# Hybrid output chunks over all 256 tokens, an inverse turned from its copy, and five steps in another order

**Trace summary.** One profiled execution on the slowest core, in us unless ns is written; L12 is line 12 of the kernel. 1 busy time (PEld: TensorE's weight loads), 2 busy tenths in 40 slices (PEclk: granted clock), 3 DMA queues, 4 the chain that ended last, 5 costly groups with the idle time before them and its releaser, 6 DMA issues.

```text
span 1013.1 us, 19786 instructions
## 1 busy us (share of the span) xinstructions
PE 996.4 (98%) x8318; PEld 976.6 (96%) x8318; DVE 621.3 (61%) x649; ACT 476.7 (47%) x525; POOL 70.3 (7%) x63
## 2 busy tenths in 40 slices
PE   9999999999999999999999999999999999999997
PEld 8999999989999999999999999999998999999996
DVE  6655555789754386555548655555789476545553
ACT  7544343654543265343446543443647274443442
POOL 0101010100000001010010101010100001010100
PEclk9999999999999999999999999999999999999999
DMA  8765656543332156656555655657451255555651
GB/s 288 251 207 167 206 180 196 165 152 100 123 124 66 63 183 196 203 190 191 198 198 163 220 186 189 205 167 234 157 180 43 84 167 179 196 198 181 200 186 42
DMA packets 136307, 172.80 MB, mean 171 GB/s; under 512 B 4309, under 2 KB 123850, under 8 KB 136266
## 3 DMA queue, kind: packets, MB, share of 16 engines
q1 hardware_dynamic: 135792, 171.63, 51.9%
q10 hardware_dynamic: 474, 0.58, 0.2%
HBM read 171.15 MB, written 1.05 MB: 170 GB/s over the span
## 4 chain that ended last, share of the span: by engine, by line
PE 91%; DVE 5%; ACT 2%; issue 1%; DMA 0%; DVEq 0%; POOLq 0%; POOL 0%; SPq 0%; ACTq 0%
PE bank L358 25%; PE bank L359 25%; PE bank L363 25%; PE bank L699 6%; PE bank L1490 2%; DVE w_lo L329 1%; ACT w_hi L317 1%; PE bank L934 1%; PE bank L918 1%; PE bank L929 1%; DVE work L1333 1%; DMA work<-in_x 0%; PE bank L1550 0%; PE bank L1581 0%; PE bank L1580 0%
## 5 line engine op out<-in xcount | busy, mean ns | idle before, releaser
L329 DVE TENSOR_TENSOR w_lo<-raw,w_hi 128x2048 fp32r<-128x2048 f32 x152 | 349.8, 2301 | 187.7 <-ACT w_hi L317 187.7
L358 PE MATMUL bank<-h_hi_rest,w_hi 128*128 128x256 f32 x1428 | 394.1, 278 | 0.4 <-DVE h_lo_rest L479 0.4
L359 PE MATMUL bank<-h_lo_rest,w_hi 128*128 128x256 f32 x1428 | 392.8, 277 | 0.0
L363 PE MATMUL bank<-h_hi_rest,w_lo 128*128 128x256 f32 x1428 | 385.2, 277 | 0.0
L317 ACT ACTIVATE w_hi<-raw 128x2048 fp32r<-128x2048 f32 x159 | 303.0, 1910 | 150.0 <-PE bank L363 139.6
L358 PEld LDWEIGHTS bank<-h_hi_rest,w_hi 128*128 128x128 f32 x1428 | 268.3, 188 | 1.2 <-DVE h_lo_rest L479 1.0
L359 PEld LDWEIGHTS bank<-h_lo_rest,w_hi 128*128 128x128 f32 x1428 | 268.2, 188 | 0.0
L363 PEld LDWEIGHTS bank<-h_hi_rest,w_lo 128*128 128x128 f32 x1428 | 264.0, 188 | 0.0
L358 PE MATMUL bank<-act_hi,w_hi 128*128 128x256 f32 x480 | 132.6, 276 | 0.0
L359 PE MATMUL bank<-act_lo,w_hi 128*128 128x256 f32 x480 | 132.6, 276 | 0.0
L363 PE MATMUL bank<-act_hi,w_lo 128*128 128x256 f32 x480 | 132.6, 276 | 0.0
(11 more groups left out here) (284 smaller groups left out, 1264.8 us busy)
## 6 DMA issues: line engine op xcount, KB each, us to landing
raw<-in_ffn_w_up SPq DMA_DIRECT2D x44, 1024.0 KB, 5.3
raw<-in_ffn_w_down SPq DMA_DIRECT2D x44, 1024.0 KB, 4.9
raw<-in_ffn_w_gate SPq DMA_DIRECT2D x43, 1024.0 KB, 5.4
raw<-in_hyb_w_in SPq DMA_DIRECT2D x14, 1024.0 KB, 5.4
raw<-in_swa_w_qkv SPq DMA_DIRECT2D x6, 1024.0 KB, 5.2
raw<-in_hyb_w_out SPq DMA_DIRECT2D x4, 1024.0 KB, 5.1
raw<-in_swa_w_o SPq DMA_DIRECT2D x4, 1024.0 KB, 5.2
raw<-in_ffn_w_gate SPq DMA_DIRECT2D x2, 512.0 KB, 6.9
```

The lines of the kernel that those rows point to most:

```text
L329: nc.vector.tensor_tensor(w_lo[slot(ch)][:], raw[:, slot(ch), :], w_hi[slot(ch)][:].bitcast(F32), ALU.subtract).then_inc(lo_split, 1)
L358: nc.tensor.matmul(out_ap, w_hi[s][:, wcols], mv_hi, start=start, stop=False, skip_group_check=True)
L359: i = nc.tensor.matmul(out_ap, w_hi[s][:, wcols], mv_lo, start=False, stop=False, skip_group_check=True)
L363: return nc.tensor.matmul(out_ap, w_lo[s][:, wcols], mv_hi, start=False, stop=stop, skip_group_check=True)
```

**Old kernel.**

| | us |
|---|---|
| median of 3 runs | 1016.62 (1014.83 to 1018.36) |
| the profiled execution | 1014.88 |
| its span, first to last instruction | 1013.1 |
| PE busy | 996.4 (98%) |
| DVE busy | 621.3 (61%) |
| ACT busy | 476.7 (47%) |
| POOL busy | 70.3 (7%) |
| DMA queue with the weights (q1) | 51.9% of 16 engines' span |

**Reference program.**

```python
for li in range(DEPTH):
    x = x + 0.5 * swiglu(rmsnorm(x, ffn1_norm[li]), ffn1_w_gate[li], ffn1_w_up[li], ffn1_w_down[li])
    h = rmsnorm(x, mix_norm[li])
    if li % 2 == 0:
        x = x + hybrid_gdn_shortconv(h, ...)      # [DeltaNet heads | gated conv] @ w_out
    else:
        x = x + sliding_window_attention(h, ...)  # 16 heads, 4 kv heads, window 128, sinks
    x = x + 0.5 * swiglu(rmsnorm(x, ffn2_norm[li]), ffn2_w_gate[li], ffn2_w_up[li], ffn2_w_down[li])
return rmsnorm(x, final_norm)
```

```python
m = jnp.einsum("bhncd,bhnsd->bhncs", k_beta, k) * decay
sol = lax.linalg.triangular_solve(m, rhs, left_side=True, lower=True, unit_diagonal=True)
```

**Patch.**

- Hybrid output chunks 0 to 2: the head tiles are multiplied for all 256 tokens at once, after both halves of m_lo.
- Inverse: the transpose is no longer accumulated (L908 and L934 go); in "left n" for n from 2 and in "last_left" PE turns the copied inverse (`turn_inverse`), and ACT copies it behind the left product (`copy_turned`).
- `norm_rstd` stands ahead of the split of c + 4 in all stages (before: in FFN 0 and the attention only).
- Behind a mixer the high half of c + 1 stands ahead of the last square.
- Hybrid, DVE: the low half of chunk c + 5 moves behind the evacuation of chunk 3, and that of c + 7 behind the phases of chunk 4.
- Attention, PE: the first scores move into the middle of chunk 4. DVE: reductions in the order 1, 0; the copy of turned probabilities waits for the turn itself and not for ACT's copy, and the one of group 1 stands between the reductions of group 2; the divisors are a step of their own; the low half of c + 6 moves behind the softmax step of chunk 4.
- End: the mean square of a token block is made in two fused steps, the first of which needs only the first half. Start: 7 warm-up matmuls for 4 ahead of the turns of x.

```diff
@@ -453,7 +453,7 @@
-        def norm_scalar(act_e, n, before_pair=None):
+        def norm_scalar(act_e, n, before_pair=None, before_last_square=None):
@@ -469,6 +469,8 @@
                 i.then_inc(h_hi_ready, 1)
+                if before_last_square is not None and j == PAIRS - 1:
+                    before_last_square()
                 square(j)
@@ -903,10 +905,13 @@
                     i.then_inc(inverse_added, 1)
+            def turn_inverse():
                 for b in range(TB):
                     for h in range(HEADS):
-                        mm(head(ACC[b], h), ident, one(inv_t, b, h), start=(h == 0), stop=False,
-                           skip_group_check=True)
+                        i = nc.tensor.transpose(head(ACC[b], h), one(inv, b, h), ident)
+                    i.then_inc(inverse_t_added, 1)
             if name[:4] == "left":
@@ -918,6 +923,8 @@
                     i.then_inc(left_done, 1)
+                if n > 1:
+                    turn_inverse()
             if name[:5] == "right":
@@ -929,11 +936,6 @@
                     i.then_inc(inverse_added, 1)
-                for b in range(TB):
-                    for h in range(HEADS):
-                        i = mm(head(ACC[b], h), one(prod, b, h), one(inv_t, b, h), start=False, stop=False,
-                               skip_group_check=True)
-                    i.then_inc(inverse_t_added, 1)
             if name == "last_left":
@@ -1175,19 +1178,25 @@
                     a(by_pair(inv, b), bank_pair(ACC[2 + b]), ACT.Copy).then_inc(inverse_copied, 1)
-                for b in range(TB if n else 0):
+            def copy_turned(n):
+                for b in range(TB):
                     act_e.wait_ge(inverse_t_added, TB * (n - 1) + b + 1)
                     a(by_pair(inv_t, b), bank_pair(ACC[b]), ACT.Copy).then_inc(inverse_t_copied, 1)
             if name[:4] == "left":
...
                     a(by_pair(prod, b), bank_pair((AUX, AUX2)[b]), ACT.Copy).then_inc(left_copied, 1)
+                if n > 1:
+                    copy_turned(n - 1)
             if name == "last_left":
...
                         .then_inc(left_copied, 1)
+                copy_turned(N_LEVEL - 1)
             if name == "last_right":
@@ -1235,14 +1244,14 @@
-            def out_part(j, tiles, fts, opens, toks=slice(0, SEQ), part=None):
+            def out_part(j, tiles, fts, opens, part=None):
                 ch = (first["hyb_out"] + j, 0)
...
                     for kt in tiles:
-                        i = product(HYB_BANKS[j][:, ft * SEQ + toks.start:ft * SEQ + toks.stop], slot(ch),
-                                    slice(kt * CW + ft * P, kt * CW + (ft + 1) * P), m_hi[:, kt, toks],
-                                    m_lo[:, kt, toks], start=(opens and ft == 0 and kt == tiles[0]), part=part)
+                        i = product(HYB_BANKS[j][:, ft * SEQ:(ft + 1) * SEQ], slot(ch),
+                                    slice(kt * CW + ft * P, kt * CW + (ft + 1) * P), m_hi[:, kt, :],
+                                    m_lo[:, kt, :], start=(opens and ft == 0 and kt == tiles[0]), part=part)
                 return i
@@ -1258,13 +1267,9 @@
             out_part(2, conv_tiles, [1], False)
-            toks = [slice(b * P, (b + 1) * P) for b in range(TB)]
-            pe.wait_ge(o_split, 1)
-            for j in range(RING):
-                out_part(j, head_tiles, range(HG), False, toks[0])
             pe.wait_ge(o_split, TB)
             for j in range(RING):
-                out_part(j, head_tiles, range(HG), False, toks[1]).then_inc(w_used, 1)
+                out_part(j, head_tiles, range(HG), False).then_inc(w_used, 1)
             out_part(RING, conv_tiles + head_tiles, range(HG), True, part=0)
@@ -1347,10 +1352,12 @@
                          conv_in[kind][:, span] if kind in conv_in else sc_tmp[m % 2][:])
+                if m == 3:
+                    split_lo(dve, (c + 2 + RING, 0))
+                for x in HYB_PLAN.get((m, 1), []):
+                    hyb_vector_phase(dve, x)
                 if m == 4:
                     split_lo(dve, (c + m + RING, 0))
-                for x in HYB_PLAN.get((m, 1), []):
-                    hyb_vector_phase(dve, x)
                 if kind in conv_in:
@@ -1374,7 +1381,7 @@
                                     ALU.subtract).then_inc(conv_split, 1)
-                if m not in (0, 4):
+                if m not in (0, 2, 4):
                     split_lo(dve, (c + m + RING, 0))
@@ -1615,8 +1622,7 @@
             turn_q(0)
-            scores(0)
-            token_chunk(4, lambda: turn_q(1))
+            token_chunk(4, lambda: (scores(0), turn_q(1)))
             scores(1)
@@ -1742,7 +1748,7 @@
-            def soft(g, divide=None):
+            def soft(g, divide=None, copy=None):
@@ -1757,8 +1763,10 @@
                 dve.wait_ge(scores_read, g + 1)
-                for b in range(TB):
+                for b in (1, 0):
                     i = v.tensor_reduce(stat(A_MAX, g, b), score_part(g, b), AX.X, ALU.max)
+                    if copy is not None and b:
+                        copy(g - 1)
                 i.then_inc(vector_step, 1)
@@ -1772,8 +1780,13 @@
             def copy_probs(g):
-                dve.wait_ge(prob_copied, 2 * g + 1)
+                dve.wait_ge(probs_transposed, g + 1)
+                if g >= 2:
+                    dve.wait_ge(values_summed, g - 1)
                 v.tensor_copy(prob_t[g % 2][:, 1024:1536], ACC[2][:]).then_inc(prob_copied, 1)
+            def divisors(g):
+                dve.wait_ge(probs_ready, g + 1)
                 v.tensor_tensor(stat(A_DEN, g), stat(A_DEN, g), stat(A_SUM, g), ALU.add) \
@@ -1815,20 +1828,24 @@
                     copy_probs(0)
+                    divisors(0)
+                    split_lo(dve, (c + 3 + RING, 0))
                 if m == 5:
-                    soft(2, norm_o)
-                if m in (1, 2, 3):
+                    soft(2, norm_o, copy_probs)
+                if m in (1, 2):
                     split_lo(dve, (c + m + RING, 0))
-            copy_probs(1)
+            divisors(1)
             lo_o(0)
...
             copy_probs(2)
+            divisors(2)
             lo_o(1)
...
             copy_probs(3)
+            divisors(3)
             lo_o(2)
@@ -1927,19 +1944,14 @@
                 else:
-                    norm_scalar(act_e, n, (lambda j: j < 2 and split_hi(act_e, (c - 1 + j, 0))) if mixed else None)
-                    if mixed:
-                        split_hi(act_e, (c + 1, 0))
+                    norm_scalar(act_e, n, (lambda j: j < 2 and split_hi(act_e, (c - 1 + j, 0))) if mixed else None,
+                                (lambda: split_hi(act_e, (c + 1, 0))) if mixed else None)
                     split_hi(act_e, (c + 2, 0))
...
                     keep_x(act_e, j)
-                if n == 0 or kind == "swa":
-                    norm_rstd(act_e, n)
-                    split_hi(act_e, (c + 4, 0))
-                else:
-                    split_hi(act_e, (c + 4, 0))
-                    norm_rstd(act_e, n)
+                norm_rstd(act_e, n)
+                split_hi(act_e, (c + 4, 0))
                 load_table(ACT.Silu)
@@ -2003,12 +2015,13 @@
             for b in range(TB):
-                dve.wait_ge(fin_sq, 2 * b + 2)
-                nc.vector.tensor_tensor(fin_v[:, b:b + 1], fin_ss[:, b, 0:1], fin_ss[:, b, 1:2], ALU.add) \
+                dve.wait_ge(fin_sq, 2 * b + 1)
+                nc.vector.tensor_scalar(fin_v[:, b:b + 1], fin_ss[:, b, 0:1], 1.0 / D, EPS, ALU.mult, ALU.add) \
                   .then_inc(fin_sum, 1)
                 dve.wait_ge(fin_sum, b + 1)
-                nc.vector.tensor_scalar(fin_v[:, b:b + 1], fin_v[:, b:b + 1], 1.0 / D, EPS, ALU.mult, ALU.add) \
-                  .then_inc(fin_var, 1)
+                dve.wait_ge(fin_sq, 2 * b + 2)
+                nc.vector.scalar_tensor_tensor(out=fin_v[:, b:b + 1], in0=fin_ss[:, b, 1:2], scalar=1.0 / D,
+                                               in1=fin_v[:, b:b + 1], op0=ALU.mult, op1=ALU.add).then_inc(fin_var, 1)
                 dve.wait_ge(fin_rstd, b + 1)
@@ -2029,7 +2042,7 @@
               .then_inc(vec_turned, 1)
-            warm(4)
+            warm(7)
             for j in range(PAIRS):
```

**Outcome.** Change in run time: -1.8%.

The changed kernel takes **997.42 us** (median of 4 runs, 997.20 to 998.98); the kernel before, run beside it, 1015.73 (4 runs, 1014.62 to 1018.36). The ratio is 0.9824, 95% interval 0.9811 to 0.9837: faster by 1.8%. The forecast was 1000.2, range 996.5 to 1004.5. The profiled execution took 997.20 us (span 995.4, where before had 1013.1), so 17.7 us are to be found where 16.4 were forecast. The time lies nearer to rival (b)'s 997.0 than to the forecast; part 4, further down, says how much of (b) came true.

A forecast was written before the change was run, and what follows sets the result against it. PE, busy for 996.4 of 1013.1 us, was taken as the bound. Gains 6.7 + 6.0 + 3.5 - 0.5 + 0.6 + 0.2 - 0.1 = 16.4 came off 1016.6, giving 1000.2 us, range 996.5 to 1004.5.

The forecast's parts named there:

- rival (b): FFNs and attention: the late silu costs nothing and the attention keeps its 1.6 us; 997.0 us, chance 0.16.
- part 4: FFNs, root before split: silu 1.9 us later, PE waits in FFN 1 and 2; with the high-half move, -0.5 us together.
- Part 1: Output chunks' head tiles: 72 matmuls of 256 columns for 144 of 128, less a 0.95 us wait; gain 6.7 us.
- the m_lo row: Profile row at the head tiles: second m_lo runs 340.94 to 341.63, read as a new PE wait of 0.95 us.
- the rule set against it: Skill's rule, N / 2.4 GHz plus about 2.5 ns start to start: head tiles 8.0 us before, 7.9 after, losing 0.95.
- Part 2: Inverse: products costing 10.74 us replaced by turns costing 4.75, the copy's wait hidden by order; gain 6.0 us.
- Rival (c): Inverse: turns let TensorE's clock fall, making the kernel slower, up to 55 us more, 1055; chance 0.02.
- Part 3: Start of the hybrid mixer: root first and DVE's w_lo reordered, removing PE waits up to the first inverse; gain 3.5 us.
- Rival (a): Hybrid mixer, attention, FFN 3: DVE eats the gain through new waits, 4.5 us lost; 1004.7 us, chance 0.17.
- Part 5: FFN 1 and 3, high half ahead of last square: first w_lo wait goes; PE wins 0.5 and 1.28 us.
- Part 6: Attention: first scores inside chunk 4 and DVE reordered, w_lo then bounding the third output chunk; gain 0.6 us.
- Part 7: Ends: one small DVE step leaves the last path, +0.2 us; three more warm-up matmuls at the start, -0.1 us.

The follow-up runs named there:

- halves: The changed kernel with the head tiles of the output chunks again in two token halves of 128 columns; 1005.11 us.
- columns: The changed kernel plus seven groups of 16 matmuls behind its last product; 128 moving columns took 0.108 us with 128 weight columns, 0.061 with 64.
- inverse_products: The changed kernel with the turned inverse again made by products (eight by the identity, second product of five levels) and no turns; 1003.69 us.
- ffn_root_late: The changed kernel with the root, in FFNs after the first, again behind the high half of the first down chunk on ScalarE; 996.39 us.
- warm_four: The changed kernel with four warm-up matmuls ahead of the turns of x for seven; 999.05 us.

**Why the prediction was right, point by point.**

The mixer's gain is measured here from place to place on PE: 3.28 us from the norm to the start of the inverse, 6.18 from there to the end of the conv tiles, 6.75 from there to the end of the head tiles, and 0.63 from there to FFN 1's sum of squares. That is the stage's 16.84.

**Part 1** (6.7): right, 6.75, and 6.76 by halves. The wait is 1.0 from start to start, as the m_lo row said. The row was also the better guide than the rule set against it, for the reason that columns shows.

**Part 2** (6.0): right, 6.2 against the kernel before and 6.0 by inverse_products. Eight turns cost 0.87 and the last eight 1.02, where 0.95 was taken. The copy's cover held. Rival (c) asked whether turns let the clock fall: it did not fall in the inverse in any of the twelve profiled executions with the turns. It fell at another place, one that is in both kernels.

**Part 3** (3.5): right, 3.3. DVE's chain ended at 236.56 where 236.7 was forecast and PE came at 237.10; the two slacks of 0.2 to 0.5 held. The term that was mis-sized is the wait for the decay sums, 0.7 from start to start for 0.3. Rival (a) fell: it was the one cause that could have cost several us, and the walk of DVE's times excluded it rightly.

**Part 5** (0.5 in FFN 1, 1.28 in FFN 3): right. The first w_lo no longer holds PE up, and PE then waits 1.1 us from start to start for the sum of squares, as VectorE is the later one there; what is left by then is the 0.63 above. In FFN 3 the 1.28 went in full.

**Part 4: the step that failed.** The late silu was to make PE wait 1.45 us in FFN 1 and 0.8 in FFN 2. PE came to the first down chunk 0.95 us behind its last product in FFN 1 and 0.24 in FFN 2, where 0.11 is the usual distance. In the stages it cost 0.9 and 0.3: six other kernels with this edit have 182.15 to 182.17 and 178.74 to 178.76, ffn_root_late 181.24 and 178.47. The forecast moved the whole chain from silu to act_lo by 1.9 us and kept its length, with the 2.16 us of silu_r from the kernel before in it. But a late silu meets less of the w_lo beside it, silu_r takes 1.36, and of the 1.9 us only 1.1 arrive. So rival (b), no price for the late silu, was about half right: 1.2 us of the 2.25 were paid. Its other half, an attention that keeps its 1.6, did not come.

**Part 6** (0.6): right, 0.7, though the stage alone seems to say more. Of its 2.18 us, 1.28 belong to part 5. Of the other 0.9, some is pace. The windows go from the start of one product ahead of FFN 3's norm to the start of the same other one, 96 products on, in the kernel before, in warm_four and in the changed kernel:

```profile
810.07:821.35 11.28, 11.28 (x98) 11.28 (x97) 9.49 (x15) 7.84 (x12) 0.00 (x0) 1.00 0.30 95
```
```profile
795.77:807.06 11.29, 11.29 (x99) 11.29 (x97) 9.49 (x15) 7.83 (x12) 0.00 (x0) 1.00 0.29 95
```
```profile
793.95:804.90 10.95, 10.95 (x99) 10.95 (x97) 9.24 (x15) 7.68 (x11) 0.00 (x0) 1.00 0.31 98
```

The changed kernel's products have the faster pace there, and gave back 0.25 us of it as a longer wait for h_lo_rest (0.64 for 0.39). warm_four has the changed kernel's attention and the pace of the kernel before: its 99.79 is 1.98 less than 101.77, and 0.70 without the 1.28. The w_lo that bounds the third output chunk was forecast rightly (0.75 us, "issue"). The split of the gain was wrong: the first scores were put down for 0.94 and bring nothing that can be told, and VectorE's order brings it all by keeping a w_lo out of the way of the turn of q.

**Part 7** (0.1): 0.1 in the last stage, which is no more than stages differ by. At the start the first product came at 10.30 for 10.18, but in the other kernels with seven warm-up matmuls it came anywhere from 9.96 to 10.71, so nothing can be told. The earlier rise of the clock that the text allowed for did come, and gave nothing back.

The profiled executions lie 1.3 us beyond the forecast. The cheaper silu is the largest piece of it, 1.1. Another 0.4 is in the stage up to the mixer's norm (0.28 gained where 0.1 was to be lost), which is as much as that stage differs by between kernels with the same text. The other parts nearly cancel with the pace, which was for the changed kernel in the attention and against it in FFN 1 and 2 (0.2 and 0.3). The rest of the 2.8 us between 1000.2 and 997.42 is where the forecast counted from: the median of 1016.62, where the profiled execution took 1014.88 and the kernel before, run beside the changed one, 1015.73. The large terms, parts 1 to 3, were right one by one, so the hit is not luck.
